# The MLP's down projections as seven products over quarter matrices with token rows as output, and a last norm along rows

## The edit

The down product of each group is done on quarters. With A the 512 x 1024 squared activations (two halves of tokens, two of features) and B the 1024 x 1024 weights, four sums of quarters of A (S1 to S4) and four of B are formed, and seven products of 256 x 512 by 512 x 512 give what eight gave; products are accumulated in PSUM and added into several quarters of the output. Tokens are now the output's partitions, so the residual is first turned to token rows (32 transposes during up0), and the last norm runs along rows. The order becomes up0, down0, up1, down1, and so on. Weights come as units of 128 x 2048 in a ring of three halves: four for an up layer, seven for a down layer; GpSimd makes the low halves of all of them. VectorE forms the sums of activations and of weights and the low halves of the activations' parts.

```
+    MIDDLE = P * 2
+    PRODUCTS = 7
+    UNITS = PRODUCTS + 4
+    A11, A22, A12, S1, S2, S3, S4 = range(PRODUCTS)
+    BANKS_X, BANKS_Y, BANKS_Z = (1, 2), (4, 5), (3, 0)
+    UP_BANKS = (6, 7) + BANKS_Z
+    UP0_C, UP0_T = FIRST_CHUNK["up0"], FIRST_TILE["up0"]
+
...
+    f_relu = [at(f"f_relu{b}", 200 + 2 * b, [P, S]) for b in range(2)]
+    f_tmp = at("f_parts", 192, [P, PRODUCTS + 1, MIDDLE])
+    T21, T11, T22, T12, T_S1, T_S2, T_S3, T_S4 = range(PRODUCTS + 1)
...
+    u_raw = [at(f"mlp_raw{r}", kb, [P, CHUNK_COLS]) for r, kb in enumerate((0, 8, 144, 152))]
+    unit_hi = [at(f"unit_hi{b}", kb, [P, CHUNK_COLS], FR) for b, kb in enumerate((16, 24, 176))]
+    unit_lo = [at(f"unit_lo{b}", kb, [P, CHUNK_COLS], FR) for b, kb in enumerate((32, 40, 184))]
+    gain_row = at("last_gain_row", 48, [P, D])
...
+    B11, B12, B22, B21 = range(4)
+    SUM_OF_UNIT = {1: 1, 2: 3, 4: 2, 6: 4}
+    RAW_OF_UNIT = (B11, B11, B11, B21, B12, B22, B11, 0, 1, 2, 3)
+
...
+    def wait_used(eng, U):
+        g, n = divmod(U, UNITS)
+        if n >= PRODUCTS:
+            eng.wait_ge(up_tile, KT * g + 2 * (n - PRODUCTS) + 2)
+        else:
+            eng.wait_ge(p_done, 2 * PRODUCTS * g + 2 * n + 2)
+
+    def unit_high(act, U):
+        if U >= 3:
+            wait_used(act, U - 3)
+        elif U:
+            act.wait_ge(tile_done, UP0_T + 4 + 2 * U)
+        wait_source(act, U)
+        act.activation(unit_hi[(U + 2) % 3][:, :], unit_source(U)[:, :], ACT.Copy).then_inc(highs_done, 1)
+
+    def unit_lower(eng, U):
+        eng.wait_ge(highs_done, ONCE + U + 1)
+        eng.wait_ge(lows_done, ONCE + U)
+        eng.tensor_tensor(unit_lo[(U + 2) % 3][:, :], unit_source(U)[:, :], unit_hi[(U + 2) % 3][:, :].bitcast(F32),
+                          ALU.subtract).then_inc(lows_done, 1)
+
...
     def mlp_gpsimd(pool):
-        for name in ORDER[:-1]:
-            dense_pool(pool, name)
-        for b in range(RING):
-            split_lo(pool, FIRST_CHUNK[LAST] + 2 + b)
+        split_lo(pool, UP0_C + 2)
+        unit_lower(pool, 0)
+        split_lo(pool, UP0_C + 3)
+        for U in range(1, UNITS * G - 4):
+            unit_lower(pool, U)
+        done = 2 * PRODUCTS * (G - 1)
+        pool.wait_ge(gain_landed, ROWS_LANDED + 16)
+        for q in range(2):
+            pool.wait_ge(p_added, done + 9 + q)
+            pool.tensor_tensor(y_rows[q][:, S:D], res_t[q][:, S:D], gain_row[:, S:D], ALU.mult).then_inc(last_gained, 1)
+        for q in range(2, TB):
+            pool.wait_ge(p_added, done + 9 + q)
+            pool.tensor_tensor(y_rows[q][:, :], res_t[q][:, :], gain_row[:, :], ALU.mult).then_inc(last_gained, 1)
 
...
+        def squares(g, c):
+            if 4 * g + c >= 1:
+                act.wait_ge(f_low, ONCE + 4 * g + c)
+            for j in (2 * c, 2 * c + 1):
+                wait_relu(act, g, j)
+                first = T21 if j % 2 == 0 else T22
+                act.activation(f_tmp[:, first:first + 2, :].rearrange("p s n -> p (s n)"), f_relu[j % 2][:, :],
+                               ACT.Square).then_inc(f_squared, 1)
+
+        def parts_high(g, c):
+            act.wait_ge(f_summed, ONCE + 4 * g + c + 1)
+            act.activation(f_hi[c][:, :, :], f_tmp[:, 1:, :], ACT.Copy).then_inc(f_high, 1)
+
...
+        for g in range(G):
+            U0 = UNITS * g
+            if g:
+                unit_high(act, U0 - 2)
+                squares(g, 0)
+                unit_high(act, U0 - 1)
+                parts_high(g, 0)
+                for c in range(1, 4):
+                    squares(g, c)
+                    unit_high(act, U0 + c - 1)
+                    parts_high(g, c)
+            for n in range(3, PRODUCTS + 2 * (g + 1 < G)):
+                unit_high(act, U0 + n)
+        norm_mlp.warm_up(act)
...
+    def mlp_vector(dve):
+        def rectified(g, j):
+            t = KT * g + j
+            if g == 0:
+                dve.wait_ge(tile_done, UP0_T + j + 1)
+                bank = (UP0_T + j) % 4
             else:
+                dve.wait_ge(up_tile, t - KT + 1)
+                bank = UP_BANKS[j % 4]
+            if t >= 2:
+                dve.wait_ge(f_squared, ONCE + t - 1)
+            dve.scalar_tensor_tensor(out=f_relu[j % 2][:, :], in0=psum[:, bank, :], scalar=0.0, in1=norm_mlp.rstd[:, :],
+                                     op0=ALU.max, op1=ALU.mult).then_inc(up_relu if g else bank_free, 1)
+
+        def sums(g, c):
+            dve.wait_ge(f_squared, ONCE + KT * g + 2 * c + 2)
+            if 4 * g + c >= 1:
+                dve.wait_ge(f_low, ONCE + 4 * g + c)
+            dve.tensor_tensor(f_tmp[:, T_S3, :], f_tmp[:, T11, :], f_tmp[:, T21, :], ALU.subtract)
+            link(dve, dve.tensor_tensor(f_tmp[:, T_S1, :], f_tmp[:, T21, :], f_tmp[:, T22, :], ALU.add))
+            link(dve, dve.tensor_tensor(f_tmp[:, T_S2, :], f_tmp[:, T_S1, :], f_tmp[:, T11, :], ALU.subtract))
+            dve.tensor_tensor(f_tmp[:, T_S4, :], f_tmp[:, T12, :], f_tmp[:, T_S2, :], ALU.subtract).then_inc(f_summed, 1)
+
+        def parts_low(g, c):
+            dve.wait_ge(f_high, ONCE + 4 * g + c + 1)
+            dve.tensor_tensor(f_lo[c][:, :, :], f_tmp[:, 1:, :], f_hi[c][:, :, :].bitcast(F32), ALU.subtract)\
+               .then_inc(f_low, 1)
+
+        def quarter(g, k):
+            return u_raw[slots[g][k]][:, :]
+
+        def weights_1(g):
+            dve.wait_ge(lows_done, ONCE + UNITS * g + 1)
+            wait_landed(dve, "down", g, B12)
+            dve.tensor_tensor(quarter(g, B11), quarter(g, B12), quarter(g, B11), ALU.subtract).then_inc(t_added, 1)
+
+        def weights_3(g):
+            wait_landed(dve, "down", g, B22)
+            dve.wait_ge(t_added, ONCE + 4 * g + 1)
+            dve.tensor_tensor(quarter(g, B12), quarter(g, B22), quarter(g, B12), ALU.subtract).then_inc(t_added, 1)
+
+        def weights_2(g):
+            dve.wait_ge(lows_done, ONCE + UNITS * g + 2)
+            dve.wait_ge(t_added, ONCE + 4 * g + 2)
+            dve.tensor_tensor(quarter(g, B11), quarter(g, B22), quarter(g, B11), ALU.subtract).then_inc(t_added, 1)
+
+        def weights_4(g):
+            dve.wait_ge(lows_done, ONCE + UNITS * g + 3)
+            wait_landed(dve, "down", g, B21)
+            dve.wait_ge(t_added, ONCE + 4 * g + 3)
+            dve.tensor_tensor(quarter(g, B11), quarter(g, B21), quarter(g, B11), ALU.subtract).then_inc(t_added, 1)
+
+        def add(g, n, banks, first_row, column, before):
+            done = 2 * PRODUCTS * g
+            for i in range(2):
+                dve.wait_ge(p_done, done + 2 * n + i + 1)
+                if done + 2 * before + i + 1 > 0:
+                    dve.wait_ge(p_added, done + 2 * before + i + 1)
+                rows = res_t[first_row + i][:, column * S:column * S + S]
+                dve.tensor_tensor(rows, rows, psum[:, banks[i], :], ALU.add).then_inc(p_added, 1)
         norm_mlp.wait_inverted(dve)
+        dve.wait_ge(bank_free, UP0_T + 4)
+        for g in range(G):
+            for c in range(4):
+                rectified(g, 2 * c)
+                if c == 2:
+                    weights_1(g)
+                if c == 3:
+                    weights_2(g)
+                rectified(g, 2 * c + 1)
+                sums(g, c)
+                parts_low(g, c)
+                if c == 2:
+                    weights_3(g)
+            if g == 0:
+                dve.wait_ge(rows_read, ONCE + 2 * TB)
+            add(g, 0, BANKS_X, 2, 0, -4)
+            add(g, 1, BANKS_Y, 0, 1, -3)
+            add(g, 2, BANKS_X, 2, 1, -2)
+            weights_4(g)
+            add(g, 3, BANKS_Z, 2, 0, 0)
+            add(g, 4, BANKS_X, 0, 1, 1)
+            if g == G - 1:
+                dve.wait_ge(last_squared, COUNTED + 2)
+                dve.tensor_scalar(right_mean[:, 0:2], right_sum[:, 0:2], 1.0 / D, EPS, ALU.mult, ALU.add).then_inc(last_mean, 1)
+            add(g, 5, BANKS_Y, 2, 1, 2)
+            if g < G - 1:
+                add(g, 6, BANKS_X, 0, 0, -1)
+        dve.wait_ge(last_rooted, COUNTED + 1)
+        dve.reciprocal(row_rstd[:, 2:TB], row_rms[:, 2:TB]).then_inc(last_inverted, 1)
+        done = 2 * PRODUCTS * (G - 1)
+        dve.wait_ge(gain_landed, ROWS_LANDED + 16)
+        for q in range(2):
+            dve.wait_ge(p_done, done + 13 + q)
+            dve.wait_ge(p_added, done)
+            dve.tensor_tensor(res_t[q][:, 0:S], res_t[q][:, 0:S], psum[:, BANKS_X[q], :], ALU.add).then_inc(p_added, 1)
+            dve.wait_ge(last_rooted, COUNTED + q + 2)
+            dve.reciprocal(row_rstd[:, q:q + 1], row_rms[:, q:q + 1]).then_inc(last_inverted, 1)
+            dve.wait_ge(last_inverted, COUNTED + q + 2)
+            dve.scalar_tensor_tensor(out=y_rows[q][:, 0:S], in0=res_t[q][:, 0:S], scalar=row_rstd[:, q:q + 1],
+                                     in1=gain_row[:, 0:S], op0=ALU.mult, op1=ALU.mult).then_inc(last_left, 1)
 
     def mlp_tensor(pe):
+        def rows(first):
+            for q in (first, first + 1):
```

(247 more changed lines are left out.)

29 lines of the change are left out of this document (11 added, 18 removed).

## The program it belongs to

```
def rmsnorm(x, g):
    y = x * lax.rsqrt(jnp.mean(x * x, axis=-1, keepdims=True) + 1e-6)
    return y * g

hm = rmsnorm(x, norm_mlp_g)
x = x + jnp.square(jax.nn.relu(hm @ w_up)) @ w_down      # w_up 1024 x 4096, w_down 4096 x 1024
return rmsnorm(x, norm_final_g)
```

## Baseline

| what | before |
|---|---|
| median of 3 runs | 1600.73 us (1599.74 to 1600.9) |
| span of the profiled execution (its own time was not listed apart) | 1599.3 us |
| TensorE busy | 1576.6 us (99%), 7712 matmuls |
| VectorE, ScalarE, GpSimd busy | 893.6, 731.5, 577.5 us |
| chain of waits that ended last | 91% TensorE |
| granted TensorE clock, mean | 0.997 |
| stretch 1356 to 1430 us (MLP): busy TensorE, VectorE, ScalarE, GpSimd | 74.00, 24.88, 18.04, 32.13 us of 74.00 |
| stretch 1579 to 1599.3 us (the end): busy TensorE, VectorE | 10.57, 8.09 us of 20.30 |

### One profiled run, no edit

The page is one execution under the profiler, slowest core; times in us unless marked ns, Lnnn a source line. Parts: engine busy times, 40 slices in busy tenths (PEclk is TensorE's granted clock), DMA queues, the critical chain, the costliest instruction groups (busy, mean ns, idle before and its releaser), DMA issues.

```text
span 1599.3 us, 20589 instructions
## 1 busy us (share of the span) xinstructions
PE 1576.6 (99%) x7712; PEld 1286.2 (80%) x7712; DVE 893.6 (56%) x1164; ACT 731.5 (46%) x880; POOL 577.5 (36%) x237
## 2 busy tenths in 40 slices
PE   9999999999999999999999999999999999999997
PEld 7888888688888788888899778668868888888886
DVE  6366211782465799989876599654433642322314
ACT  5365222434345788887864432874243322222221
POOL 1422454134342233222224656343413434443441
PEclk9999999999999999999999999999999999999998
DMA  5421243222246899999964325102312223233221
GB/s 203 126 73 53 80 145 118 79 79 79 105 138 244 359 420 401 388 392 393 390 269 157 105 94 163 51 27 80 132 53 79 79 105 105 79 105 105 83 102 53
DMA packets 49762, 251.57 MB, mean 157 GB/s; under 512 B 9952, under 2 KB 12768, under 8 KB 23456
## 3 DMA queue, kind: packets, MB, share of 16 engines
q1 hardware_dynamic: 43344, 237.90, 40.6%
q0 software_dynamic: 5184, 8.40, 1.4%
q10 hardware_dynamic: 1168, 4.39, 0.7%
HBM read 235.05 MB, written 16.78 MB: 157 GB/s over the span
## 4 chain that ended last, share of the span: by engine, by line
PE 91%; DVE 3%; DMA 2%; ACT 2%; POOL 1%; issue 1%; SPq 0%; DVEq 0%; ACTq 0%
PE psum L233 26%; PE psum L235 26%; PE psum L234 26%; PE psum L2380 2%; PE psum L2415 1%; PE psum L1073 1%; PE psum L2403 1%; PE psum L1351 1%; POOL w_lo L149 1%; PE psum L2673 1%; DMA moe_w<-in_w_moe 1%; PE psum L723 1%; PE psum L2697 1%; PE psum L1052 1%; DMA k_mem_rows<-k_mem 1%
## 5 line engine op out<-in xcount | busy, mean ns | idle before, releaser
L149 POOL TENSOR_TENSOR w_lo<-raw,w_hi 128x2048 fp32r<-128x2048 f32 x90 | 414.7, 4607 | 647.3 <-ACT w_hi L143 612.4
L143 ACT ACTIVATE w_hi<-raw 128x2048 fp32r<-128x2048 f32 x95 | 181.5, 1911 | 318.5 <-PE psum L235 318.0
L233 PE MATMUL psum<-x_hi,w_hi 128*128 128x512 f32 (+1 forms) x816 | 316.3, 388 | 1.0 <-POOL w_lo L149 1.0
L234 PE MATMUL psum<-x_lo,w_hi 128*128 128x512 f32 (+1 forms) x816 | 314.1, 385 | 0.0
L235 PE MATMUL psum<-x_hi,w_lo 128*128 128x512 f32 (+1 forms) x816 | 314.1, 385 | 0.0
L1369 DVE TENSOR_TENSOR moe_lo<-moe_w,moe_hi 128x2048 fp32r<-128x2048 f32 x100 | 228.1, 2291 | 33.5 <-ACT moe_hi L1359 32.3
L1359 ACT ACTIVATE moe_hi<-moe_w 128x2048 fp32r<-128x2048 f32 x100 | 191.2, 1915 | 31.9 <-PE psum L235 18.3
L233 PEld LDWEIGHTS psum<-x_hi,w_hi 128*128 128x128 f32 x816 | 153.3, 188 | 33.4 <-issue 3.0
L234 PEld LDWEIGHTS psum<-x_lo,w_hi 128*128 128x128 f32 x816 | 153.3, 188 | 31.0 <-issue 0.7
L235 PEld LDWEIGHTS psum<-x_hi,w_lo 128*128 128x128 f32 x816 | 153.3, 188 | 30.7
L233 PE MATMUL psum<-y_hi,w_hi 128*128 128x512 f32 x352 | 137.9, 392 | 0.0
(11 more groups left out here) (401 smaller groups left out, 2842.1 us busy)
## 6 DMA issues: line engine op xcount, KB each, us to landing
raw<-in_w_dense SPq DMA_DIRECT2D x95, 1024.0 KB, 4.8
moe_w<-in_w_moe_ahead SPq DMA_DIRECT2D x54, 1024.0 KB, 13.9
moe_w<-in_w_moe SPq DMA_DIRECT2D x48, 1024.0 KB, 13.1
yrow<-expert_rows SPq DMA_DIRECT2D x8, 512.0 KB, 7.4
res<-in_x SPq DMA_DIRECT2D x4, 512.0 KB, 6.7
decay<-in_decay SPq DMA_DIRECT2D x8, 256.0 KB, 5.2
hn_rows<-hn_tok ACTq DMA_DIRECT2D x4, 512.0 KB, 5.7
out<-res SPq DMA_DIRECT2D x3, 512.0 KB, 2.6
```

What stands on the lines that cost most here:

```text
L143: act.activation(w_hi[c % RING][:, :], raw[c % RING][:, :], ACT.Copy).then_inc(hi_ready, 1)
L149: pool.tensor_tensor(w_lo[c % RING][:, :], raw[c % RING][:, :], w_hi[c % RING][:, :].bitcast(F32), ALU.subtract).then_inc(lo_ready, 1)
L233: pe.matmul(out, lh, rh, start=first, stop=False, **more)
L234: pe.matmul(out, lh, rl, start=False, stop=False, **more)
```

## Timing with the edit

The edit cost 1.2% of the run time.

The kernel got slower: 1618.95 us (4 runs, 1618.67 to 1620.13) against 1600.24 us for the kernel before (4 runs, 1599.42 to 1600.9). The ratio is 1.0115, 95% interval 1.0102 to 1.0128, so 18.7 us more. (The spans of the two profiled executions, in the table, lie 17.6 us apart.)

A forecast was written before the change was run, and what follows sets the result against it. The prediction took TensorE to bound the MLP. From 1600.7 us it took 21.8 for matmuls, added 3.6 for transposes, 32 for stalls and 2 for product units, and took 4 for the end: 1612.5, predicted as 1612 us, range 1592 to 1625.

The forecast's parts named there:

- late weight units: In the product units of the MLP: 5.44 us available for each 4.61 us GpSimd unit, costing some 2 us more.
- Fewer matmuls: In the four down layers: 168 matmuls instead of 192 each, saving 5.4 us per layer, 21.8 us in four.
- transposes: The 32 added transposes on TensorE were to add about 3.6 us.
- VectorE's SBUF-only operations wait out a GpSimd instruction: On VectorE: operations with both operands in SBUF wait out a whole GpSimd instruction, 4.61 us per unit.
- The chain ends 16 us after the up layer: Last low parts end 16 us after each up layer; 36 matmuls fill 8.2 us, stalling TensorE about 8 us per group.
- ScalarE's 1.9 us for a weight unit: Near each up layer's end: ScalarE's 1.91 us unit comes ahead of the parts' high halves, as a chain link.
- the price of a wait was taken as its length: At TensorE's stall in each group: counted as about 8 us, 32 us in all, with no term for matmuls behind it.
- The end 4 us shorter: At the kernel's end: eight gain multiplications, 5.35 us, shrink to one half row block and a larger store, about 4 us less.

## Review

### Why the prediction was right in its direction and short in its size

The forecast was 1612 us, slower; measured were 1618.95 us. The main cause of the slowdown is that TensorE stands still once per group, 7.2 to 7.7 us and 29 us in all, for the low parts of the last pair of hidden tiles, and then starts again at half clock, which adds 9 us by the starts of its matmuls. These losses outweigh the 21.8 us of matmuls that the seven products save. The low parts are late because VectorE's operation that makes them sits out a 4.6 us instruction of GpSimd, behind two sums of weights in VectorE's queue.

The forecast lies close partly by luck: it left out the 9 us of the slow starts, but it set the waits 3 us and the late weight units about 1 us too high.

- **Fewer matmuls, 21.8 us, and transposes, 3.6 us.** Right: 96 matmuls at 0.227 us, and the transposes took 3.3 us. With GpSimd's low halves cut to a sixteenth (from the fourth weight unit on), which takes its instructions out of VectorE's way, the kernel took 1585.82 us in one run, 14.4 us under the kernel before, with one wait of 7.5 us still in it, in the first group.
- **VectorE's SBUF-only operations wait out a GpSimd instruction.** Right. The low-part operation took 4.8 to 4.9 us in the changed kernel; with only ScalarE's order of two operations exchanged, so that it began ahead of GpSimd's, it took 2.02 us and the kernel 1607.24 us. The Trainium skill ("SBUF — State Buffer", section "Who interferes with whom") has the same rule: issue order decides who blocks, and the loser blocks fully. These runs show both cases, 2.02 and 4.79 us.
- **The chain ends 16 us after the up layer, with 8.2 us of cover: 8 us per group, 32 in all.** Right within a tenth: about 15 us, and a wait of 7.7 us once and 7.15 us three times, 29.1 us. One link of it cost nothing by itself: ScalarE's 1.9 us for a weight unit ran beside VectorE's small sums, and with it moved behind the parts the low-part operation began no sooner (2.4 us after the start of TensorE's last matmul before the wait, in both) but was 2.8 us shorter. The links in VectorE's own queue counted: moving one weight sum of 2.28 us out of the chain cut the wait by 2.2 us per group (1612.54 us), and narrowing all the weight sums to a sixteenth, with GpSimd's work kept, cut the waits to 7.8 us in all and brought the kernel to 1588.96 us in one run.
- **The step that failed: the price of a wait was taken as its length.** The sum put at nothing what follows it. After each wait the matmuls started 0.43 us apart for some 3 to 6 us, with a granted clock of 0.51 (1.2 GHz) where it is 1.00 (2.4 GHz) else. With 27 unused matmuls fed into each wait the clock stayed at 1.00 and the kernel took 1613.19 us, 5.8 us less. The sum forecast 11.8 us more than before and 18.7 were measured, 6.9 us short; this missing term of 9 us is more than that, and the terms that were too large made up for part of it. Of the 9 us the fed waits gave back 5.8; most of the rest fits with TensorE's waits for GpSimd's units, which rose by 0.7 us for matmuls and by 3.0 us for weight loads.
- **Two microseconds for late weight units.** Too much for the changed kernel: its matmuls waited 0.2 us and its weight loads 0.8 us for them. They come once the larger wait goes: with ScalarE's two operations exchanged and one weight sum moved into the down stage the kernel took 1605.62 us instead of the expected 1598 to 1603, as TensorE's matmuls then waited 9.7 us for GpSimd.
- **The end 4 us shorter.** It was 3.2 us shorter. GpSimd's last two gain multiplications ran to 1608.01 us, past the start of TensorE's last matmul (1606.97 us). ScalarE scaled their results first and began the squares for the last rows only at 1609.10 us; no run tried it otherwise.

### What to carry to other kernels

Before work is moved from TensorE to elementwise engines, lay VectorE's operations on two SBUF operands and GpSimd's instructions on one time line as if they shared one engine, and ask which of them stands at the end of a chain that TensorE waits for. There an exchange of two operations of a third engine can be worth a good part of the arithmetic saved: here it gave 11.7 us, against 21.8 us of matmuls saved. Add to each wait of some microseconds the matmuls behind it at half clock (here 1.5 to 2.8 us behind each wait of 7 us), and expect gains along one chain to stop adding up when the next engine (here GpSimd, 4.6 us for each 5.4 us of product) becomes the limit.

### What the runs showed of the hardware that was not expected

- GpSimd is made to wait as well. In the changed kernel a weight sum of VectorE began at 1494.75 us amid back-to-back units and took 5.98 us, of which 2.28 are its own; GpSimd's units, 4.6 us alone, took up to 6.50 us. VectorE thus gets its turn between two GpSimd instructions, even when these have no pause between them.
- A VectorE operation on two columns is held too: the scale and offset of two row means (128x2) took 2.87 us from 1597.98 us on, and ended when GpSimd's unit did (1600.82 us). With GpSimd's low halves cut to a sixteenth the same operation took 0.61 us.
- A wait of 2.2 to 2.7 us was followed by slow matmuls in some groups and not in others: in the kernel with ScalarE's two operations exchanged and one weight sum moved the granted clock stayed at 1.00 through the first two groups' waits and fell in the last two.
